# Attention's log-weights from inclusive sums, and four scalings moved from VectorE to ScalarE, in a hybrid layer

**Profiler page.** The page is one execution under the profiler, slowest core; times in us unless marked ns, Lnnn a source line. Parts: engine busy times, 40 slices in busy tenths (PEclk is TensorE's granted clock), DMA queues, the critical chain, the costliest instruction groups (busy, mean ns, idle before and its releaser), DMA issues.

```text
span 3510.9 us, 46602 instructions
## 1 busy us (share of the span) xinstructions
PE 2342.9 (67%) x16321; PEld 1422.8 (41%) x16321; DVE 2317.2 (66%) x5421; ACT 868.0 (25%) x2400; POOL 2300.6 (66%) x2091
## 2 busy tenths in 40 slices
PE   7673546885847859757858858768847783444477
PEld 6553425564524536534525536434524450000011
DVE  3536887677697597767687597767686668444400
ACT  3330012332313223313214223314212311111122
POOL 1001776556657677677777677677687778777775
PEclk9876567898869879978869869888958885555555
DMA  7632899999989999999999999999999999999999
GB/s 226 229 149 89 306 349 321 350 393 335 332 304 363 410 381 406 412 403 397 409 368 389 409 378 412 409 400 406 408 356 371 407 410 355 402 409 409 409 402 373
DMA packets 392249, 1267.87 MB, mean 361 GB/s; under 512 B 43789, under 2 KB 95058, under 8 KB 382802
## 3 DMA queue, kind: packets, MB, share of 16 engines
q0 software_dynamic: 294912, 1073.87, 79.1%
q1 hardware_dynamic: 78674, 149.06, 11.7%
q10 hardware_dynamic: 18432, 41.95, 3.3%
HBM read 1225.89 MB, written 38.83 MB: 360 GB/s over the span
## 4 chain that ended last, share of the span: by engine, by line
POOL 24%; PE 23%; DMA 20%; DVE 19%; issue 9%; ACT 3%; DVEq 2%; ACTq 1%; SPq 0%; POOLq 0%
DMA v_ring<-in_peer_v,idxT 14%; PE zz L1494 13%; POOL u_ring L682 12%; POOL v_ring L697 10%; DVE u_ring L1071 6%; PE rr L1494 4%; DMA u_ring<-in_peer_u,idx 4%; PE va L1494 4%; PE ox L1494 2%; DMA u_ring<-in_peer_v,idxT 1%; POOL u_ring L697 1%; DMA work<-d_w 1%; DVE work L1403 1%; DVE work L1405 1%; DVE work L1128 1%
## 5 line engine op out<-in xcount | busy, mean ns | idle before, releaser
L682 POOL DMA_INDIRECT u_ring<-in_peer_u,idx x1024 | 1182.8, 1155 | 770.1 <-DVE work L1419 322.7
L1071 DVE SCALAR_TENSOR_TENSOR u_ring<-u_ring,hn_t 128x1024 f32<-128x1024 f32 x1024 | 1223.7, 1222 | 392.2 <-DMA u_ring<-in_peer_u,idx 388.2
L697 POOL DMA_INDIRECT v_ring<-in_peer_v,idxT x960 | 1048.6, 1092 | 397.7 <-issue 251.3
L1494 PE MATMUL va<-v_ring,column 128*32 128x256 f32 x7680 | 741.1, 488 | 618.0 <-DMA v_ring<-in_peer_v,idxT 571.0
L1494 PE MATMUL zz<-work 128*128 128x256 f32 (+3 forms) x3232 | 724.7, 385 | 69.3 <-DVE work L1253 16.7
L1494 PEld LDWEIGHTS zz<-work 128*128 128x128 f32 (+1 forms) x3232 | 541.2, 207 | 273.7 <-issue 138.2
L1494 PEld LDWEIGHTS va<-v_ring,column 128*32 128x32 f32 x7680 | 194.5, 123 | 1101.4 <-DMA v_ring<-in_peer_v,idxT 903.3
L761 ACT ACTIVATE column<-onehot,wT 128x32 f32<-128x32 f32 x1024 | 285.6, 315 | 804.1 <-PE va L1494 781.0
L1494 PE MATMUL rr<-work,later 128*128 128x512 f32 x144 | 102.7, 836 | 43.3 <-DVE work L1272 31.4
L1494 PEld LDWEIGHTS zz<-work,w_q_t 128*128 128x128 f32 x1024 | 124.0, 202 | 11.5 <-issue 11.5
L1494 PE MATMUL zz<-work,w_q_t 128*128 128x128 f32 x1024 | 128.6, 288 | 0.0
(11 more groups left out here) (247 smaller groups left out, 2441.7 us busy)
## 6 DMA issues: line engine op xcount, KB each, us to landing
work<-d_w SPq DMA_DIRECT2D x42, 1024.0 KB, 8.5
work<-in_w_out ACTq DMA_DIRECT2D x64, 512.0 KB, 7.8
u_ring<-in_peer_u,idx POOLq DMA_INDIRECT x1024, 10.4
v_ring<-in_peer_v,idxT POOLq DMA_INDIRECT x960
work<-d_kT SPq DMA_DIRECT2D x36, 256.0 KB, 7.8
work<-d_v SPq DMA_DIRECT2D x36, 256.0 KB, 6.6
work<-in_x SPq DMA_DIRECT2D x16, 512.0 KB, 7.9
w_q_t<-in_peer_w_q SPq DMA_DIRECT2D x1, 8192.0 KB, 26.7
```

The lines of the kernel that those rows point to most:

```text
L682: g.indirect_dma_start(u_ring[:, n % RU, :], None, u_rows, bass.IndirectOffsetOnAxis(idx[b % 2][:, s:s + 1], 0)).then_inc(u_landed[n % RU] ...
L697: g.indirect_dma_start(v_row(n), None, v_rows, bass.IndirectOffsetOnAxis(idxT[b % 3][:, t:t + 1], 0)).then_inc(v_landed[slot] if slot < RV ...
L1071: v.scalar_tensor_tensor(u_ring[:, m % RU, :], u_ring[:, m % RU, :], 1.0, hn_t[b % 2][:, :], ALU.mult, ALU.mult, accum_out=dots[:, s:s + 1 ...
L1494: return t_.matmul(out_, lhsT, rhs, start=start, stop=stop, skip_group_check=True)
```

**Starting point.**

- median of 3 runs: 3505.12 us (3502.07 to 3508.99)
- profiled execution, its own time: 3512.66 us
- its span: 3510.9 us
- TensorE matmul / weight load, busy: 2342.9 us (67%) / 1422.8 us
- VectorE busy: 2317.2 us (66%)
- ScalarE busy: 868.0 us (25%)
- GpSimd busy: 2300.6 us (66%)
- mean transfer rate: 361 GB/s
- share of the transfers in the queue of gathers: 79.1%

**Computes.**

```python
# attention, per block of 128 queries; z: scaled scores
log_keep = jnp.where(mask, jax.nn.log_sigmoid(-z), 0.0)
log_after = lax.cumsum(log_keep, axis=3, reverse=True) - log_keep
weights = jnp.where(mask, jnp.exp(jax.nn.log_sigmoid(z) + log_after), 0.0)
out = jnp.einsum('bhqk,bhkd->bhqd', weights, vh)
# gated delta rule, per chunk; G: running sum of the log decay
rhs = jnp.concatenate([v * beta[..., None], k_beta * jnp.exp(G)[..., None]], axis=-1)
k_dec = k * jnp.exp(g_last[..., None] - G)[..., None]
# PEER
u = u_table[eb]
act = jax.nn.gelu(jnp.einsum('thkd,td->thk', u, xb)) * gb
out = jnp.einsum('thk,thkd->td', act, v_table[eb])
```

**Change tried.** In attention, `att_u` now starts as a plain copy of the scores z, made by ScalarE between the absolute value and the exponential, once the product with the values of the key block before has read that tile. The triangular matrices swap their diagonal (`later` holds it, `rest` does not), so that the sums include the key itself: z minus the inclusive sum equals min(z,0)-l minus the exclusive one. VectorE's operation for `att_u` goes, and it forms `att_sp` from the copy in SBUF instead of from PSUM. TensorE's next scores wait for the logarithm instead of for that operation. In the recurrent part, the scalings of values and keys with beta and the decays go from VectorE (a full 128x512 tile each) to ScalarE (one operation per head, 128x128), and the keys are scaled straight from PSUM, without the copy `gk`.

```diff
-            select(later[:, :], ALU.is_gt, 0, [[-1, P]], 1)
-            select(rest[:, :], ALU.is_ge, 0, [[1, P]], -1)
+            select(later[:, :], ALU.is_ge, 0, [[-1, P]], 1)
+            select(rest[:, :], ALU.is_gt, 0, [[1, P]], -1)
...
                 a.activation(t_qd, bank(zz, 0), ACT.Exp).then_inc(qd_exp, 1)
-                act.wait_ge(start_turned, 2 * b + 1)
-                a.activation(gk, bank(ox, 1), ACT.Copy).then_inc(start_copied, 1)
                 at("start", 1)
                 act.wait_ge(decay_arg, b + 1)
                 a.activation(t_dt, t_dt, ACT.Exp).then_inc(decay_exp, 1)
+                beta = ab_in[:, GH:2 * GH]
+                for h in range(GH):
+                    a.activation(kbg_w[:, h:h + 1], ex[:, h:h + 1], ACT.Copy, scale=beta[:, h:h + 1])
+                    a.activation(heads(t_vb, 4)[:, h, :], heads(gv, 4)[:, h, :], ACT.Copy, scale=beta[:, h:h + 1])
+                act.drain()
+                act.wait_ge(start_turned, 2 * b + 1)
+                for h in range(GH):
+                    a.activation(heads(t_kd, 4)[:, h, :], heads(bank(ox, 1), 4)[:, h, :], ACT.Copy, scale=ex[:, 4 + h:5 + h])
+                    last = a.activation(heads(t_kbg, 4)[:, h, :], heads(bank(ox, 1), 4)[:, h, :], ACT.Copy,
+                                        scale=kbg_w[:, h:h + 1])
+                last.then_inc(start_copied, 1)
...
                         a.activation(att_l[hg], bank(zz, hg), ACT.Abs)
+                        if t:
+                            act.wait_ge(pv_done, 2 * t - 1 + hg)
+                        a.activation(att_u[hg], bank(zz, hg), ACT.Copy)
                         act.drain()
                         a.activation(att_l[hg], att_l[hg], ACT.Exp, scale=-1.0)
...
-                dve.wait_ge(ex_done, b + 1)
-                v.tensor_tensor(kbg_w, beta, ex[:, 0:4], ALU.mult)
-                v.tensor_tensor(heads(t_vb, 4), heads(gv, 4), spread(beta, 4, P), ALU.mult)
-                dve.wait_ge(start_copied, 2 * b + 1)
-                v.tensor_tensor(heads(t_kd, 4), heads(gk, 4), spread(ex[:, 4:8], 4, P), ALU.mult)
-                dve.drain()
-                v.tensor_tensor(heads(t_kbg, 4), heads(gk, 4), spread(kbg_w, 4, P), ALU.mult)
                 midway(0.5)
...
-                        sp = v.scalar_tensor_tensor(att_sp[hg], bank(zz, hg), 0.0, att_l[hg], ALU.max, ALU.add)
+                        sp = v.scalar_tensor_tensor(att_sp[hg], att_u[hg], 0.0, att_l[hg], ALU.max, ALU.add)
...
-                        if t:
-                            dve.wait_ge(pv_done, 2 * t - 1 + hg)
-                        v.scalar_tensor_tensor(att_u[hg], bank(zz, hg), 0.0, att_l[hg], ALU.min,
-                                               ALU.subtract).then_inc(z_used, 1)
...
                         if t:
-                            pe.wait_ge(z_used, 2 * t - 1 + hg)
+                            pe.wait_ge(l_done, 2 * t - 1 + hg)
```

More of the change, by code:

```diff
@@ L412, in hybrid_layer_kernel @@
         sp_done = sem("sp_done")
-        z_used = sem("z_used")
         later_done = sem("later_done")
```

**Predicted.** From 450 us on, gathers of expert rows were taken to pace the kernel. Some 9 us less, some 3 us given back in the key steps, 6 us net, gave 3499 us, between 3480 and 3524.

**Effect.** Slower: a run takes 2.2% more time than it did.

The changed kernel takes 3581.41 us (3577.56 to 3587.94) against 3505.19 us: ratio 1.0218, 95% interval 1.0206 to 1.023. It is 76 us slower, and the prediction of 3499 us with a range to 3524 us was wrong.

A forecast was written before the change was run, and what follows sets the result against it.

The forecast's parts named there:

- VectorE's 65 us of saved work: VectorE loses 49 us of subtractions and 16 us of scalings; little of the 65 us lies on the path.
- The recurrent part's start: Three scalings leave VectorE's chain: about 14 us over blocks with gathers, half taken back by transfers; 1 to 2 in block 0.
- ScalarE has room for 74 us more: Over the run, ScalarE can take 42 us of copies and about 32 us of scalings.
- 2 us more per inner key step: On ScalarE, copy waits for the product, exponential and logarithm follow: 28 steps, mostly hidden under transfers, some 3 us given back.
- The strongest way to the other side: In key steps ScalarE's later logarithm isn't hidden and TensorE stands: 1 us a step, 28 us, about 3524 us.
- The chance of 0.24 for a slower kernel: Whole kernel: slower 0.24, against 0.39 for within 0.2% and 0.37 for faster by over 0.2%.

**Why the prediction was wrong.**

The main cause of the 76 us: in each of attention's 28 inner key steps (a key step takes one block of 128 keys; the last one of each block of queries is not counted) ScalarE now waits for TensorE's product with the values of the key block before, since the copy of the scores overwrites the tile which that product reads, and the copy stands ahead of the exponential and the logarithm. Until then ScalarE made the next step's logarithm while TensorE summed expert rows and multiplied with the values. With the wait the step is one chain, TensorE to ScalarE to VectorE and back, and ScalarE's copies lie in that chain. The step grew from 11.76 to 15.80 us, all key steps from 474.9 to 557.4 us. With a second pair of tiles for the copies, so that this wait never bites, the kernel took 3492.98 us, 0.995 of the kernel before; with nothing but the wait and the copies added to the kernel before, it took 1.0223 of it, as the changed kernel does with 1.0218. Both ends are shown.

Point by point:

- *VectorE's 65 us of saved work lies off the path in key steps.* Right as far as the runs tell. The key steps before ran at 401 to 407 GB/s of transfers in blocks 3 to 7, and the changed kernel's VectorE is 60 us less busy while the kernel is slower. With the second pair of tiles, where VectorE is spared its 49 us in the key steps and the wait is gone, the kernel took 5.6 us less than with the moved scalings alone (3498.61 us), and the two intervals overlap.
- *The recurrent part's start becomes 14 us shorter, about half of it given back.* Right in direction, and a little more stayed: 11 us in the trace, and with the scalings alone the kernel took 0.997 (0.9956 to 0.9983), 10.6 us less.
- *ScalarE has room for 74 us more.* True as a sum (931.0 busy of 3587.8 us) and of no use: 72 copies added alone cost 5 us, the same copies with the wait cost 83 together. Room in a sum says nothing about a place in a chain.
- *The copy must wait for the product, and exponential and logarithm move behind it: 2 us more per inner key step, mostly hidden under the transfers, 3 us given back.* This is the step that failed. The mechanism was named; its size and its hiding were wrong. In the trace the first half's logarithm ends 6.00 us after the absolute value begins, it was 1.99; of the 4.0 us more, 0.6 is the copy, the rest is mostly the wait (95.8 us of idle time in 28 steps, 3.4 each). The step's period grew by the same 4.0 us, 113 us in all, and the transfers fell from 407 to 322 GB/s in block 6. Only 31 us of the 113 were hidden: in the last key step of each block TensorE and VectorE had waited 49.0 us for expert rows, and now wait 2.8. More was not to be had there, since these waits were used up. The gathers could not run further ahead either, as they fill rings of 9 and 8 slots: GpSimd asks for the next row when VectorE or TensorE has used one, and those now stood behind ScalarE (a slot of the second ring that comes free ends 241.7 of the 480.1 us for which its gathers wait).
- *The strongest way to the other side: the later logarithm isn't hidden, 1 us a step, 28 us, 3524 us.* That way is what happened, at nearly three times the price. That the wait added alone costs 27 us (1.0078), this rival's number, is chance: there the inner steps grow by 60.7 us, 2.2 each, and 28.8 us come back in the blocks' last steps. The chance of 0.24 for a slower kernel was too low: in the stretch of 106 us that it was read from, TensorE was busy 90.87 us, which left 15 us to take up a wait of TensorE.

What makes wait and copies together (83 us) cost more than apart (27 and 5)? Three things show in the traces. First, the transfers give back only once: the wait alone lengthens the inner steps by 60.7 us and gets 28.8 back, wait and copies lengthen them by 108.2 us and get 26.9 back. Second, the copies count only once the chain is closed: in the kernel before, the logarithm was done before VectorE came for it, 0.83 us earlier on the average of the inner steps; with the wait alone that reserve is down to 0.12 us, and what is added then comes through. Third, TensorE's part of the chain becomes slower (of the granted clock, 1.0 is the level of 2.4 GHz and 0.5 that of 1.2 GHz; the mean of a stretch mixes both). In the key steps of block 6 the clock fell from 0.88 before to 0.78 in the changed kernel, and in those of blocks 2 to 7 nearly the same matmuls (2248 and 2288) are busy 395.82 us in place of 346.40.

Not all of these 49 us lie on the chain. Cut at the end of the product's first half and at the start of the second `att_sp`, an inner step of the kernel before has 1.39 us on ScalarE's side and 10.45 on TensorE's, one of the changed kernel 4.43 and 11.33. So of the longer step 3.0 us stand on ScalarE's side and 0.9 on TensorE's, 85 and 25 us over the 28 steps. From the wait alone to wait with copies, ScalarE's side grows by 1.07 us, about the two copies, and TensorE's by 0.65 us at a clock of 0.74 in place of 0.80: 30 and 18 us. With the copies ahead of the wait, where the first half's should have cost nothing, ScalarE's side grows by 0.68 us and TensorE's by 0.67, and the kernel took 1.0205.

The page "TensorE: Matmul & The Clock Gate" of the Trainium skill, in its part on the HAM clock gate, says that the clock is passed or halved by how busy the engine has lately been. The trace agrees in part: the clock on TensorE's side of the step was 0.88 before, 0.80 with the wait alone and 0.72 in the changed kernel, and TensorE stood idle ahead of its sums over later keys for 43.3, 88.7 and 120.6 us in that order; but with the copies alone it stood idle there for 73.5 us, at a clock of 0.90. That the new waits lower the clock is therefore argued and not shown: no run held the clock fixed.

**What to carry to other kernels.**

When an operation moves to another engine, its waits move with it, and they hold back everything behind it in that engine's program order; look for what now waits for what before adding up busy times, and follow the new chain once around the loop. A tile that is overwritten earlier than before needs a second buffer, or its writer a place behind the work that others wait for: here the changed kernel lost 76 us with one buffer and gained 16 us with two. "Hidden under the transfers" holds only as far as engines wait for transfers that can catch up meanwhile: here they had waited 49 us in the blocks' last key steps, and 31 of 113 us were hidden.

**What the runs showed of the hardware.**

A loss of overlap went along with a lower granted clock, and so with slower matmuls on the chain that had just been laid bare: on TensorE's side of an inner key step the clock fell from 0.88 to 0.72, and the mean of the 144 matmuls with `later` (the sums over later keys) rose from 836 ns to 978 ns in the changed kernel, with the same shapes; with a second pair of tiles for the copies it is 780 ns. The rows of the kernel before, the changed one and the one with the second pair (busy us, mean ns, idle before):

```profile
L1494 PE MATMUL rr<-work,later 128*128 128x512 f32 x144 | 102.7, 836 | 43.3 <-DVE work L1272 31.4 <-DVE work L1269 11.4
```

```profile
L1494 PE MATMUL rr<-work,later 128*128 128x512 f32 x144 | 126.6, 978 | 120.6 <-DVE work L1273 84.1 <-DVE work L1276 36.5
```
```profile
L1494 PE MATMUL rr<-work,later 128*128 128x512 f32 x144 | 97.2, 780 | 43.6 <-DVE work L1276 30.2 <-DVE work L1273 13.2
```

A copy of 128x512 from PSUM took 0.592 us on ScalarE, the operation it replaced 0.682 us on VectorE, and `att_sp` takes 0.692 us on VectorE with both inputs in SBUF against 0.684 with one in PSUM: reading the copy saved nothing.
